# Later kv jobs, keys in two buffers and a re-planned softmax stage in a hybrid attention layer on eight cores

### What does this kernel compute?

```python
h = _rmsnorm(x, norm_g) * (1 + scale) + shift        # scale, shift, gate = silu(c) @ w_ada + b_ada
z = h @ w_in + b_in                                  # the same weights for the 256 context tokens
c_q, c_kv, k_pe, gate_a, q_s, k_s, v_s, gate_b, mg_a, mg_b = jnp.split(z, offsets, axis=-1)
q_mla = (_rmsnorm(c_q, qn_g) @ w_uq).reshape(B, S, MLA_HEADS, MLA_NOPE + MLA_ROPE)
kv = (_rmsnorm(c_kv, kvn_g) @ w_ukv).reshape(B, S, MLA_HEADS, MLA_NOPE + MLA_V)
# rotary positions on q_pe, k_pe, q_s, k_s
a_heads = softmax(q_mla @ [k_nope, k_pe].T * scale) @ v_mla          # all 512 + 256 keys, 8 heads
b_heads = softmax([band |i-j| <= 128, context keys, sink]) @ v_s     # 16 heads, 4 key groups
y_a = (a_heads * silu(gate_a)) @ w_ba ;  y_b = (b_heads * silu(gate_b)) @ w_bb
out = (sigmoid(mg_a) * y_a + sigmoid(mg_b) * y_b) @ w_o
x = x + gate * out ;  return _rmsnorm(x, final_g)
```

### What was edited?

The kv jobs begin two units earlier, and from job 55 on they stand three units apart, so that the last one is at step 133 and not 126. The windowed tiles begin at step 140 and not 133, and the latent scores at step 189 and not 193; the transposes in between get a new order. The keys of a group lie in one of two buffers and are made three steps earlier. VectorE takes the reciprocal of the row sum and scales the probabilities itself, for which ScalarE had a stage. The rotation of the own queries has a scratch tile of its own. The bias of ckv is added to the accumulated row, once, and not by matmuls. At the end, the final gain is applied earlier to three of the four column blocks, the table of the square root is loaded earlier, and the last scaling is shared by ScalarE and VectorE, each followed by one store.

```diff
-JOB0 = 11
+JOB0, OWN_JOBS = 9, 55
 X_BEFORE = {1: 0, 5: 1, 11: 2, 18: 3, 25: 4, 31: 5, 36: 6, 40: 7}
-JOB_STEP = {(m, i): JOB0 + 11 * (8 * m + i) // 6 for m in range(ROUNDS) for i in range(8)}
+
+JOB_STEP = {(m, i): JOB0 + 11 * (8 * m + i) // 6 + max(0, 7 * (8 * m + i - OWN_JOBS) // 6) for m in range(ROUNDS) for i in range(8)}
 
 for _g, _m in X_BEFORE.items():
-    JOB_STEP["sq", _m] = max(2 * _g + 6, JOB0 - 1)
+    JOB_STEP["sq", _m] = 2 * _g + 6
...
-    plan(_e + 9 + _t, "ckv_fix", _t)
-    plan(_e + 10 + _t, "ckv_out", _t)
-plan(_e + 16, "ckv_rstd", dve=1)
-plan(_e + 16, "kpe_f")
-plan(_e + 17, "kpe_add")
-plan(_e + 19, "kpe_rope", dve=1)
-plan(_e + 22, "kpe_split")
+    plan(_e + 7 + _t, "ckv_fix", _t)
+    plan(_e + 8 + _t, "ckv_out", _t)
+plan(_e + 9, "kpe_f")
+plan(_e + 10, "kpe_add")
+plan(_e + 14, "kpe_rope", dve=1)
+plan(_e + 14, "ckv_rstd", dve=1)
+plan(_e + 17, "kpe_split")
 for _t in range(KB_MLA):
-    plan(_e + 18 + _t, "ckv_norm", _t)
+    plan(_e + 15 + _t, "ckv_norm", _t)
...
-        plan(_s - 2, "keys2", _t // 2, dve=1)
+        plan(_s - (5 if _t else 2), "keys2", _t // 2, dve=1)
     plan(_s, "swa_scores", _t, act=2, dve=1)
-    plan(_s + 5, "swa_probs", _t, act=1, dve=-3)
-    plan(_s + 3, "swa_norm", _t)
-    plan(_s + 6, "swa_split", _t)
+    _p = 5 + _t % 2
+    plan(_s + _p, "swa_probs", _t, act=1, dve=2 - _p)
+    plan(_s + _p + 1, "swa_split", _t)
     if _t % 2:
         plan(_s + 9, "swa_values", _t // 2, act=1, dve=1)
-for _r in range(RT):
-    plan(_e + 27 + 4 * _r, "ckv_F", _r, act=1, dve=1)
-_l = last_unit("uq", 1)
-plan(_l + 3, "qn_T", dve=1)
-for _i in range(PAIRS):
-    plan(_l + 6 + 4 * _i, "qabs", _i, act=1, dve=1)
-_l = last_unit("uq", 2)
-plan(_l + 2, "qpe_rope")
-plan(_l + 5, "qpe_T", act=1, dve=1)
-_l = max(last_unit("uq", 1) + 6 + 4 * PAIRS, last_unit("uq", 2) + 7)
+
+for _r, _at in enumerate((16, 19, 25, 28)):
+    plan(S0_AT + _at, "ckv_F", _r, act=1, dve=1)
+_l = max(last_unit("uq", 1) + 3, S0_AT + 34)
+plan(_l, "qn_T", dve=1)
+for _i, _at in enumerate((3, 7, 9, 11)):
+    plan(_l + _at, "qabs", _i, act=1, dve=1)
+_l = max(_l + 13, last_unit("uq", 2) + 4)
+plan(_l - 3, "qpe_rope")
+plan(_l, "qpe_T", act=1, dve=1)
+_l += 2
 for _i in range(PAIRS):
     _s = _l + 6 * _i
     plan(_s, "mla_scores", _i, act=2, dve=1)
     plan(_s + 5, "mla_probs", _i, act=1, dve=-2)
-    plan(_s + 4, "mla_norm", _i)
...
+    if _n < 3:
+        plan(last_unit("wo", _n) + 5, "wo_gain", _n)
...
-        k2_lo = at("k2_lo", 81, [P, KEYS], F32R)
+        k2_lo = (at("k2_lo0", 81, [P, KEYS], F32R), at("k2_lo1", 111, [P, KEYS], F32R))
...
-        k2_hi = at("k2_hi", 119.25, [P, KEYS], F32R)
+        k2_hi = (at("k2_hi0", 119.25, [P, KEYS], F32R), at("k2_hi1", 108.75, [P, KEYS], F32R))
...
-            for n in range(4):
-                sp.wait_ge(y_final, n + 1)
-                sp.dma_start(out_d[:, n * N:n * N + N], x_own[:, n * N:n * N + N]).then_inc(stored, 16)
-            sp.wait_ge(stored, 4 * 16)
+            sp.wait_ge(y_vector, 2)
+            sp.dma_start(out_d[:, 2 * N:4 * N], x_own[:, 2 * N:4 * N]).then_inc(stored, 16)
+            sp.wait_ge(stored, 2 * 16)
...
-                        pe.wait_ge(const_made, 2)
                         tb_start(stage)
                         for v in range(2):
                             for half in range(2):
                                 c0 = half * MC
-                                mm(ps[:, 4 + v, c0:c0 + MC], sel[:, half, v, :], row_acc[:, :], start=True, stop=False)
-                                ins_ = mm(ps[:, 4 + v, c0:c0 + MC], ones[0:1, :], kv_bias[0:1, c0:c0 + MC], start=False, stop=True)
+                                ins_ = mm(ps[:, 4 + v, c0:c0 + MC], sel[:, half, v, :], row_acc[:, :], start=True, stop=True)
...
                     elif stage == "keys2":
-                        if i:
-
-                            act.wait_ge(swa_s, 2 * i)
+                        if i >= 2:
+                            act.wait_ge(swa_s, 2 * i - 2)
                         else:
                             act.wait_ge(ks_roped, 2)
                         src = ks_f[64 * (i % 2):64 * (i % 2) + 64, i // 2, :]
-                        act.copy(k2_hi[0:64, :], src)
-                        act.copy(k2_hi[64:P, :], src).then_inc(k2_hi_done, 1)
+                        act.copy(k2_hi[i % 2][0:64, :], src)
+                        act.copy(k2_hi[i % 2][64:P, :], src).then_inc(k2_hi_done, 1)
...
-                    elif stage == "swa_norm":
-                        act.wait_ge(swa_inv, i + 1)
-                        act.activation(sprob[:, i % 2, :], sprob[:, i % 2, :], ACT.Copy, scale=row_inv[:, i % 2:i % 2 + 1]).then_inc(swa_prob, 1)
-                    elif stage == "mla_norm":
-                        act.wait_ge(mla_inv, i + 1)
-                        act.activation(prob[:, i % 2, :], prob[:, i % 2, :], ACT.Copy, scale=row_inv[:, i % 2:i % 2 + 1]).then_inc(mla_prob, 1)
...
+                            act.activation(root_scratch, eps_c[0:OWN], ACT.Sqrt).then_inc(root_table, 1)
...
+            act.wait_ge(y_inv, 1)
+            act.wait_ge(y_gain, 2)
+            for i in range(2):
+                cols = slice(i * N, i * N + N)
+                act.activation(x_own[:, cols], x_own[:, cols], ACT.Copy, scale=out_ms[:, 4:5]).then_inc(y_scalar, 1)
+            act.wait_ge(y_scalar, 2)
+            act.dma_start(out_d[:, 0:2 * N], x_own[:, 0:2 * N]).then_inc(stored, 16)
...
+                        if i == ROUNDS - 2:
+
+                            dve.wait_ge(const_in, 5 * 16)
+                            dve.wait_ge(row_added, i)
+                            n = edge(tt(row_acc[:, :], row_acc[:, :], kv_bias[:, :], ALU.add))
+                            after(n)
...
-                        dve.wait_ge(qs_roped, sum(("qs_out", c) in DVE_AT[v] for v in DVE_AT if v < u for c in range(2)))
...
-                            dve.wait_ge(qs_roped, 1)
...
-                        if i == 0:
-                            dve.wait_ge(ks_roped, 1)
                         n = edge(chunk_z("qs", i))
                         after(n)
-                        rope_own(zT[0:OWN, Z_SLOT["qs", i], :], 8, k_rot[0:OWN, 0:N]).then_inc(qs_roped, 1)
+                        rope_own(zT[0:OWN, Z_SLOT["qs", i], :], 8, e[0:OWN, :]).then_inc(qs_roped, 1)
...
+                        dve.wait_ge(swa_inv, i + 1)
+                        ts(sprob[:, i % 2, :], sprob[:, i % 2, :], row_inv[:, i % 2:i % 2 + 1], None, ALU.mult).then_inc(swa_prob, 1)
...
+                        dve.wait_ge(mla_inv, i + 1)
+                        ts(prob[:, i % 2, :], prob[:, i % 2, :], row_inv[:, i % 2:i % 2 + 1], None, ALU.mult).then_inc(mla_prob, 1)
...
+                    elif stage == "wo_gain":
+                        cols = slice(i * N, i * N + N)
+                        dve.wait_ge(y_sq, i + 1)
+                        tt(x_own[:, cols], x_own[:, cols], fin_g[:, cols], ALU.mult).then_inc(y_gain, 1)
+
+            dve.wait_ge(y_gain, 3)
             dve.wait_ge(y_sq, 4)
             dve.tensor_reduce(out_ms[:, 4:5], out_ms[:, 0:4], AX.X, ALU.add).then_inc(y_sum, 1)
             dve.wait_ge(y_root, 1)
-            n = edge(dve.reciprocal(out_ms[:, 4:5], out_ms[:, 4:5]))
-            after(n)
-            for i in range(4):
-                cols = slice(i * N, i * N + N)
-                stt(x_own[:, cols], x_own[:, cols], out_ms[:, 4:5], fin_g[:, cols], ALU.mult, ALU.mult).then_inc(y_final, 1)
+            dve.reciprocal(out_ms[:, 4:5], out_ms[:, 4:5]).then_inc(y_inv, 1)
+            dve.wait_ge(y_inv, 1)
+            cols = slice(2 * N, 3 * N)
+            ts(x_own[:, cols], x_own[:, cols], out_ms[:, 4:5], None, ALU.mult).then_inc(y_vector, 1)
+            cols = slice(3 * N, 4 * N)
+            stt(x_own[:, cols], x_own[:, cols], out_ms[:, 4:5], fin_g[:, cols], ALU.mult, ALU.mult).then_inc(y_vector, 1)
...
+    bias_rows = np.zeros((P, MC), np.float32)
+    for half in range(2):
+        bias_rows[64 * half:64 * half + 2] = b_in[c_kv + half * MC:c_kv + half * MC + MC]
```

More of the change, by code:

```diff
@@ L320, in build @@
         junk = at("junk", 106.75, [P, N])
-        kv_bias = at("kv_bias", 108.75, [1, RANK])
+        kv_bias = at("kv_bias", 109.75, [P, MC])
         row_acc = at("row_acc", 110.75, [P, MC])
@@ L389, in build @@
         out_ms = small[0:OWN, 207:212]
+        root_scratch = small[0:OWN, 255:256]
         silu_c = small[:, 212:244].rearrange("p (k v) -> p k v", v=2)
@@ L427, in build @@
             "mla_scores mla_negmax mla_exp mla_inv mla_prob ckv_T_hi_done ckv_T_ready mla_lat lat_out")
-        gate_made, wb_read, wa_read, merged, y_read, y_added, y_sq, y_sum, y_root, y_final = sems(
-            "gate_made wb_read wa_read merged y_read y_added y_sq y_sum y_root y_final")
+        gate_made, wb_read, wa_read, merged, y_read, y_added, y_sq, y_gain, y_sum, y_root, y_inv, y_vector, y_scalar, root_table = sems(
```

(20 more changed lines are left out.)

### What did one profiled run look like?

One profiled execution on the slowest core, in us unless ns is written; L12 is line 12 of the kernel. 1 busy time (PEld: TensorE's weight loads), 2 busy tenths in 40 slices (PEclk: granted clock), 3 DMA queues, 4 the chain that ended last, 5 costly groups with the idle time before them and its releaser, 6 DMA issues.

```text
span 591.3 us, 9129 instructions; the slowest of 8 cores (582.8 to 591.3 us)
## 1 busy us (share of the span) xinstructions
PE 508.1 (86%) x3118; PEld 281.3 (48%) x3118; DVE 284.5 (48%) x482; ACT 142.3 (24%) x257; POOL 21.8 (4%) x20
## 2 busy tenths in 40 slices
PE   1579999999999998999857887999999999786661
PEld 0246766676667765543314443546554555222110
DVE  1065563545736754525686564554347025543113
ACT  1234041331504030202476243111233000000001
POOL 0021010101101010000000000000000000000000
PEclk9999999999999998996998799999999999979996
DMA  7999999999999896961899697999999989999981
GB/s 214 329 348 336 333 344 321 336 348 320 348 339 320 289 320 200 288 214 39 281 314 278 193 297 233 320 343 336 345 343 322 343 285 309 258 367 339 353 328 36
DMA packets 25789, 174.57 MB, mean 295 GB/s; under 512 B 3153, under 2 KB 3473, under 8 KB 6034
## 3 DMA queue, kind: packets, MB, share of 16 engines
q1 hardware_dynamic: 24098, 166.79, 84.7%
q10 hardware_dynamic: 1648, 7.21, 4.2%
HBM read 173.46 MB, written 0.52 MB: 294 GB/s over the span
## 4 chain that ended last, share of the span: by engine, by line
PE 64%; DMA 18%; DVE 7%; issue 4%; ACT 4%; SPq 1%; DVEq 0%; ACTq 0%
DMA raw<-in_stream 18%; PE ps L581 17%; PE ps L638 12%; PE ps L627 9%; PE ps L548 7%; PE ps L692 3%; PE ps L703 3%; PE ps L633 2%; PE ps L717 1%; PE ps L799 1%; PE ps L819 1%; PE ps L675 1%; PE ps L598 1%; DVE small L1085 1%; PE ps L728 1%
## 5 line engine op out<-in xcount | busy, mean ns | idle before, releaser
L581 PE MATMUL ps<-raw,own 128*64 128x512 f32 x480 | 119.1, 624 | 3.3 <-DVE row_acc L1151 1.6
L548 PE MATMUL ps<-raw,small 128*2 128x256 f32 x768 | 57.6, 403 | 21.6 <-DMA raw<-in_stream 21.5
L638 PE MATMUL ps<-w,hi 128*128 128x512 f32 x192 | 62.5, 407 | 0.0
L581 PEld LDWEIGHTS ps<-raw,own 128*64 128x64 f32 x480 | 30.8, 140 | 53.5 <-issue 51.4
L627 PE MATMUL ps<-hi,w 128*128 128x290 f32 x256 | 55.8, 310 | 0.3 <-issue 0.2
L627 PEld LDWEIGHTS ps<-hi,w 128*128 128x128 f32 x256 | 40.6, 189 | 17.0 <-issue 17.0
L581 PE MATMUL ps<-raw,m_F 128*64 128x512 f32 x128 | 31.0, 601 | 17.1 <-DMA raw<-in_stream 16.3
L638 PEld LDWEIGHTS ps<-w,hi 128*128 128x128 f32 x192 | 34.3, 188 | 17.4 <-issue 11.2
L1194 DVE TENSOR_TENSOR ckv<-ps,ckv 128x1024 f32<-128x1024 f32 x21 | 25.6, 1220 | 31.2 <-PE ps L638 31.2
L880 ACT COPY ada_rows<-ps 128x256 f32<-128x256 f32 x24 | 8.9, 372 | 124.1 <-PE ps L548 122.7
L627 PE MATMUL ps<-lo,w 128*128 128x290 f32 x128 | 38.0, 297 | 0.0
(11 more groups left out here) (257 smaller groups left out, 725.4 us busy)
## 6 DMA issues: line engine op xcount, KB each, us to landing
raw<-in_stream SPq DMA_DIRECT2D x151, 1024.0 KB, 12.8
x<-in_x SPq DMA_DIRECT2D x8, 772.0 KB, 15.1
w_uk<-in_w_uk ACTq DMA_DIRECT2D x1, 2048.0 KB, 13.8
w_uv<-in_w_uv ACTq DMA_DIRECT2D x1, 2048.0 KB, 14.7
bias_bc<-in_bias_bc ACTq DMA_DIRECT2D x15, 128.0 KB, 7.6
blob<-in_blob SPq DMA_DIRECT2D x1, 640.0 KB
kpe_raw<-in_w_kpe SPq DMA_DIRECT2D x1, 512.0 KB, 16.2
x_own<-in_x_own ACTq DMA_DIRECT2D x1, 512.0 KB, 12.1
```

Source lines behind the costliest of these rows:

```text
L548: ins_ = mm(ps[32 * k:32 * k + 2, bank, 0:MC], silu_c[:, 4 * a + k, :], raw[:, u % RAWS, k * MC:k * MC + MC], start=a == 0, stop=a == 3)
L581: ins_ = mm(ps[row:row + OWN, bank, :], tokens[:, k, :], raw[:, u % RAWS, k % 2 * N:k % 2 * N + N], start=k < 2, stop=k >= 2 * UNITS_OF[ki ...
L638: ins_ = mm(ps[:, b + t, :], h[x_part][:, rows], wk[:, w_part, kk * N:kk * N + N], start=kk == 0 and n == 0, stop=kk == 1 and n == 2)
```

### How fast was the old version?

| what | before |
|---|---|
| median of 3 runs | 595.68 us |
| the profiled execution's own time | 592.85 us |
| its span, slowest core | 591.3 us |
| PE busy | 508.1 us, 86% |
| DVE busy | 284.5 us, 48% |
| ACT busy | 142.3 us, 24% |
| moved by DMA | 174.57 MB, mean 295 GB/s |
| chain that ended last | PE 64%, DMA 18%, DVE 7%, ACT 4%, issue 4% |

### What was predicted before the run?

TensorE and its chain of small steps were taken to bound 262 to 370 us, the weight stream from 500 us on. Terms 3.5 + 2.6 + 7 + 2 = 15.1 us, from 595.7 to about 580.5 us, range 569 to 590.

### What happened to the run time?

The kernel now needs 1.2% more time.

The kernel after took 601.86 us, the median of 5 runs; the kernel before took 595.68 us, now also the median of 5. One run of each was in a slower state of the chip (612.35 and 609.66 us), and the ratio is formed from the other four of each: it is 1.012, with a 95% interval of 1.0083 to 1.0156, slower by some 7 us. The profiled execution took 602.6 us, its slowest core spans 601.0 us.

The account below looks back on a forecast made before the run.

Parts of the forecast that it names:

- The rival that was named: VectorE, scaling in softmax stretch, becomes limiting: about 20 us idle added against 6 saved, 610 us; over 2% slower 0.06.
- The bias products: In the row broadcast, four pairs of full fp32 matmuls lying on the chain go, saving 3.5 us.
- The end: At the kernel's end, the 1.28 us table load moves ahead and two engines share the last scalings, saving 2.6 us.
- The softmax stretch: From 262 to 370 us, a shorter chain saves 7 of 22.3 us TensorE idle time, plus 2 us of lowered clock.
- That gains in the stretch pass on to the end: Buffers come free as TensorE uses them, so what 262 to 370 us gains, the weight stream and end gain too.

### Why was the prediction wrong?

The prediction was 580.5 us, between 569 and 590 us, with 0.61 on faster by over 2% and 0.33 on within 2%. Measured were 601.86 us against 595.68 us, a ratio of 1.012 (1.0083 to 1.0156).

**The main cause of the slowdown.** The kv jobs (the keys and values of all tokens, 8 rounds of 8), which end later, also begin two steps of the weight stream earlier (`JOB0` 9 and not 11). Then the first job of each of the first three rounds is issued while ScalarE, VectorE and GpSimd are still splitting its weights; TensorE works in order and stands, 4.0 us once and 5.2 us in two more waits. At the first place the kernel before stood too, 4.4 us for the stream, so about 1.5 us of that wait is new; at the other two it did not stand. Behind these two the granted clock fell to 0.50, and the 384 job matmuls of 128x290 took 101.6 us and not 97.7 us as with the jobs put back. This stretch had no slack: from 60 to 120 us the kernel before had TensorE busy for 60.0 of 60 us. With the jobs put back to step 11 and the rest of the change kept, the kernel took 591.13 us where the kernel before took 594.44 us, a ratio of 0.9946; with the early start alone in the kernel before it took 602.65 us, a ratio of 1.0142. With only the jobs of the first three rounds put back, the ratio was 0.9934. So the early start costs about 8 to 10 us, and the rest of the change gains about 3 us.

**The step that failed.** The sum had no term for the early start. It read the change of the job steps as a stretching of the last eight jobs alone, and rests on no row from before 262 us, where the plan was changed as well. In its place the runs show a cost of 8 to 10 us. A diff line with two numbers in it, 9 and 55, was priced for one of them. The rival that was named, VectorE as the new limit with about 20 us of added idle time and 610 us, was not what happened either: VectorE was busy for 28.9 of the 40 us from 300 us on, where it was 26.7 us, and TensorE's idle time from the row broadcast to unit 180 of the stream rose by 1.9 us.

**The bias products, 3.5 us.** Right: these matmuls are gone, and the row broadcast of the ckv bias, which begins the stage behind the last kv job, takes 1.97 us, where it took 7.1 us (261.74 to 268.88 us). Of the other 1.6 us about 1.2 us is the clock, which was 0.50 in the last 4.6 us of it before and is 1.00 now; the remaining 0.5 us is not explained.

**The end, 2.6 us from an earlier table load and last scalings shared by two engines.** The mechanism was right: from the last stream matmul to the last scaling it is 2.6 us less. But two stores of 256 KB, where there were four of 128 KB, end 4.25 us behind the last scaling and not 2.6 us; about 1.0 us is left. The sum had no term for the stores.

**The softmax stretch, 7 us of idle time and 2 us of clock.** Neither came. From the row broadcast to unit 180 of the stream TensorE was idle for 24.2 us where it was 22.3 us, and the clock was 0.89 where it was 0.90. (That the clock from 262 to 300 us rose from 0.82 to 0.98 is no gain: the first 20 us of this window now hold the last kv jobs.) The prediction took the three-unit spacing of the last jobs for a gain. It is none that reaches the end: without it, and with jobs from step 11, the kernel took 588.72 us against 591.13 us with it. It moves the first two tiles of windowed attention into the steps at which VectorE has the bias and rotation of the second query block; one wait of TensorE, for the last piece of the first tile's split, is 8.2 us with the spacing and 2.9 us without. Without the spacing TensorE was idle for 19.6 us of the stage, so 2.7 of the 7 us were there to be had. Turning VectorE's order round at one step, so that the row maximum of the second tile stood ahead of that rotation, brought the wait to 7.4 us and left the time where it was (1.0131), because ScalarE's order leads back to the same rotation.

**That gains in the stretch pass on to the end.** The stretch brought no gain by which to see this. What was seen is the counterpart: a lag made at the start was still there at the end, 12.7 us at unit 108, 7.7 us at unit 180 and 9.7 us at the last unit with the early start alone.

**A further lag.** Between units 72 and 84, about 4.5 us are lost in the kernel with the jobs put back to step 11, which takes from the gain of the rest. By its trace ScalarE stands 7.1 us, until the last constant has landed, TensorE waits 1.9 us for ScalarE behind it, and the granted clock is 0.68 from 150 to 160 us. Loading the enlarged bias rows behind the other constants did not remove it: the last constant landed later still, and TensorE waited 3.5 us. Why it lands later is open.

### What carries over to other kernels?

In an engine that works in order, a job planned ahead of its operand stops all that stands behind it: before moving a job earlier, read from the trace when its last operand is ready, round by round, and what slack the engine has there. Price every number that a diff of a schedule changes, in the stretch where it acts, even if the change is meant for another stretch. A spacing that clears one stretch is worth only what is left some dozens of units later, so compare kernels by the time at equal units of work, and stages by what begins and ends them, not by busy time or by fixed windows alone.

### What was not expected of the hardware?

Two stores of 256 KB on two queues ended 4.25 us behind the last scaling, four of 128 KB on one queue, each issued behind its own scaling, 2.6 us behind theirs. On all 8 cores the slower of the two was the one on ScalarE's queue, 3.9 us from issue to landing against 3.0 us on SyncE's. And short waits cost more than they last: waits of 2.9, 2.4 and 1.9 us were each followed by a granted clock of 0.50 for some us, at which the same 128x290 matmul takes 0.45 us and not 0.29 us. The 384 job matmuls took 101.6 us in the kernel after, which has the first two of these waits and begins its jobs at half clock, 97.7 us with the third alone and 93.8 us with none of them.
